# Other places for the SSD and head buffers, and the first weights of each part fetched while the part ahead runs

**Trace summary.** The page is one execution under the profiler, slowest core; times in us unless marked ns, Lnnn a source line. Parts: engine busy times, 40 slices in busy tenths (PEclk is TensorE's granted clock), DMA queues, the critical chain, the costliest instruction groups (busy, mean ns, idle before and its releaser), DMA issues.

```text
span 3043.6 us, 49606 instructions; the slowest of 8 cores (3012.3 to 3043.6 us)
## 1 busy us (share of the span) xinstructions
PE 2542.0 (84%) x14824; PEld 1293.4 (42%) x14824; DVE 1507.6 (50%) x2774; ACT 1538.5 (51%) x2950; POOL 1106.7 (36%) x1608
## 2 busy tenths in 40 slices
PE   1157777599998998999997777769999899799999
PEld 0133333245555553444453333324555555344444
DVE  0037777334443346465473777723444334546654
ACT  0346555248888344245362645534888734434522
POOL 1154444401111555345454444430111255434443
PEclk9578888799999999999998888889999999999999
DMA  9752221410001339586654322131000223956753
GB/s 175 215 112 46 39 36 26 70 36 15 15 9 37 90 68 168 120 144 136 128 118 87 48 36 35 25 69 36 15 16 9 63 70 74 176 106 123 134 107 72
DMA packets 78748, 236.00 MB, mean 78 GB/s; under 512 B 9654, under 2 KB 13878, under 8 KB 77466
## 3 DMA queue, kind: packets, MB, share of 16 engines
q0 software_dynamic: 53056, 158.42, 31.6%
q1 hardware_dynamic: 25436, 74.42, 7.5%
HBM read 369.83 MB, written 21.38 MB: 129 GB/s over the span
## 4 chain that ended last, share of the span: by engine, by line
PE 62%; DVE 10%; DMA 9%; issue 8%; ACT 7%; POOL 2%; another core or an unknown queue 1%; DVEq 0%; POOLq 0%; ACTq 0%; SPq 0%
PE ps L114 54%; PE ps L117 4%; DMA wup<-w_up 4%; PE ps L121 4%; DMA wof<-w_out 3%; ACT agv L124 2%; DMA wv<-w_v 1%; DVE acc L139 1%; DVE yv L127 1%; DVE agv L139 1%; POOL actT L127 1%; DVE acc L127 1%; ACT acc L124 1%; DVE xdt L127 1%
## 5 line engine op out<-in xcount | busy, mean ns | idle before, releaser
L114 PE MATMUL ps<-hT,wup 128*128 128x512 bf16 x2816 | 626.8, 382 | 40.8 <-DMA wup<-w_up 40.7
L139 DVE SCALAR_TENSOR_TENSOR agv<-ps,pfm_sb,agv 128x511 f32<-128x511 f32 x704 | 482.2, 743 | 87.7 <-ACT agv L124 72.8
L114 PEld LDWEIGHTS ps<-hT,wup 128*128 128x128 bf16 x2816 | 275.4, 98 | 379.3 <-issue 61.0
L124 ACT ACTIVATE agv<-ps,pfm_sb 128x512 f32<-128x512 f32 x352 | 268.0, 780 | 236.0 <-POOL actT L127 137.6
L124 ACT ACTIVATE PT<-ps 128x512 bf16<-128x512 f32 (+3 forms) x640 | 317.7, 531 | 70.4 <-PE ps L114 58.6
L127 POOL TENSOR_TENSOR actT<-agv 128x512 bf16<-128x512 f32 x176 | 223.3, 1269 | 308.3 <-ACT agv L124 295.7
L158 POOL TENSOR_SCALAR_AFFINE_SELECT PT<-PT 128x128 bf16<-128x128 bf16 x256 | 73.4, 296 | 684.4 <-ACT PT L124 681.3
L114 PE MATMUL ps<-wdn,actT 128*128 128x512 bf16 x1408 | 309.3, 379 | 1.5 <-POOL actT L127 1.5
L114 PE MATMUL ps<-hT,wqk 128*128 128x512 bf16 x1024 | 264.4, 382 | 40.4 <-DMA wqk<-w_qk 40.4
L127 POOL TENSOR_TENSOR x<-x,tb 128x512 f32<-128x512 f32 x128 | 162.3, 1268 | 320.3 <-DVE tb L127 320.3
L114 PE MATMUL ps<-hT,wx 128*128 128x512 bf16 x768 | 238.4, 466 | 33.3 <-DVE acc L139 19.7
(11 more groups left out here) (182 smaller groups left out, 3979.3 us busy)
## 6 DMA issues: line engine op xcount, KB each, us to landing
wup<-w_up POOLq DMA_DIRECT2D x176, 512.0 KB, 7.0
wx<-w_xbc POOLq DMA_DIRECT2D x96, 256.0 KB, 3.9
x<-x SPq DMA_DIRECT2D x48, 512.0 KB, 4.1
y<-x SPq DMA_DIRECT2D x32, 512.0 KB, 2.6
wa<-w_ada POOLq DMA_DIRECT2D x6, 2048.0 KB, 24.8
wdn<-w_down POOLq DMA_DIRECT2D x22, 512.0 KB, 13.3
wof<-w_out SPq DMA_DIRECT2D x16, 512.0 KB, 4.7
xt<-x SPq DMA_DIRECT2D x16, 512.0 KB, 3.8
```

Source lines behind the costliest of these rows:

```text
L114: return NO_INST if self.h is None else self.h.matmul(out, lhsT=lhsT, rhs=rhs, start=start, stop=stop)
L124: return NO_INST if self.h is None else self.h.activation(out=out, in_=in_, func=func, **kw)
L139: return NO_INST if self.h is None else self.h.scalar_tensor_tensor(out=out, in0=in0, scalar=scalar, in1=in1, op0=op0, op1=op1)
```

**Old kernel.**

| | before |
|---|---|
| time, median of 3 runs | 3038.77 us (3036.43 to 3041.22) |
| the profiled execution's own time | 3045.09 us |
| its span on the slowest core (3012.3 to 3043.6 us over the cores) | 3043.6 us |
| TensorE busy | 2542.0 us, 84% |
| VectorE busy | 1507.6 us, 50% |
| ScalarE busy | 1538.5 us, 51% |
| GpSimd busy | 1106.7 us, 36% |
| mean granted TensorE clock of a core | 0.929 to 0.932 of full speed |
| wqk, a head: KB, median from issue to landing | 512 KB, 5.1 us |
| wv, a half: the same | 1024 KB, 23.8 us |
| wz: the same | 2048 KB, 17.6 us |
| wx, a tile of 128 channels: the same | 256 KB, 3.9 us |
| wdt: the same | 32 KB, 2.9 us |

**Task.**

```python
h = rms_norm(x, norm1_g) * (1 + scale1) + shift1
proj = h @ w_in                                   # q, k, v, z, xbc, dt
q, k = rms_norm(q), rms_norm(k)                   # 8 heads of 128
y_attn = rms_norm(moba_attention(q, k, v))        # own block and top 3 past blocks of 256
xbc = silu(causal_dwconv(xbc, conv_ssm_w, conv_ssm_b))        # width 4
dt = softplus(dt + dt_bias)
y = ssd_chunked(xs * dt, dt * a, bm, cm) + xs * d_skip        # 16 heads of 64, state 128
y_ssm = rms_norm(y * silu(z))                     # per group of 512
x = x + gate1 * (concat(y_attn, y_ssm) @ w_out)
h = rms_norm(x, norm2_g) * (1 + scale2) + shift2
u = causal_dwconv(h @ w_up, conv_w, conv_b)       # width 3, 2 * 2816 channels
x = x + gate2 * ((silu(u_g) * u_val) @ w_down)
```

**Patch.** Buffers take other places, so that some of attention's first weights lie where nothing of the last SSD pair is still needed, and `wx` and `wdt` where the end of the FFN needs nothing. `wv` becomes two tiles, `qT` and `wqk` change places. GpSimd issues `wqk` of head 0, both halves of `wv` and `wqk` of head 1 at the start of the last SSD pair, behind waits for what lay in those places; and `wdt` and the first two `wx` after the last up-projection of the FFN (for the first sequence: ahead of the normalising of its rows). The second `wup` tile is issued within head 7 and no longer in the tail, and both wait for head 7's projections.

```diff
-LAST_HEAD = {2: [("wu", 0)], 14: [("ra", 0)], ...
+LAST_HEAD = {2: [("wu", 0)], 4: [("wu", 1)], 14: [("ra", 0)], ...
@@ tail_order
         for k in range(8):
             yield ("nt", 0, 3, k)
+        yield ("fx", 0)
     yield ("m", 4 * NJ - 1)
@@ pool_ssd_order
+        if p == 7:
+            yield ("qkv", 0)
@@ build, SSD buffers
     r = Room(YR)
+    R = r.ring("R", 2, [128, 2048], BF16)
+    xD = r.ring("xD", 16, [128, 512], BF16)
     wz = r.one("wz", [128, 8, 1024], BF16)
-    wx = r.ring("wx", 3, [128, 8, 128], BF16)
-    wdt = r.one("wdt", [128, 8, 16], BF16)
-    xD = r.ring("xD", 16, [128, 512], BF16)
+    MT = r.ring("MT", 12, [128, 512], BF16)
     BT = r.ring("BT", 2, [128, 2, 512], BF16)
...
     szT = r.ring("sz", 4, [128, 512])
+    naT = r.one("naT", [128, S], BF16)
+    wx = r.ring("wx", 3, [128, 8, 128], BF16)
+    wdt = r.one("wdt", [128, 8, 16], BF16)
     xdt = r.ring("xdt", 2, [128, 1024], BF16)
     xdtt = r.ring("xdtt", 2, [128, 1024], BF16)
-    MT = r.ring("MT", 12, [128, 512], BF16)
     hin = r.one("hin", [128, 1024])
     hinb = r.ring("hinb", 2, [128, 1024], BF16)
-    R = r.ring("R", 2, [128, 2048], BF16)
-    naT = r.one("naT", [128, S], BF16)
@@ build, head buffers
-    wv = r.one("wv", [128, 8, 1024], BF16)
+    wv = r.ring("wv", 2, [128, 8, 512], BF16)
...
-    wq = r.ring("wqk", 2, [128, 8, 2, 128], BF16)
+    qT = r.ring("qT", 2, [128, S], BF16)
     kT0 = r.one("kT", [128, S], BF16)
     r = Room(r.off + KB)
     junk_b = r.one("junk", [128, 1024], BF16)
-    qT = r.ring("qT", 2, [128, S], BF16)
+    wq = r.ring("wqk", 2, [128, 8, 2, 128], BF16)
@@ act_turn
             e.wait_ge(*PS.of("qk1", b, 7, 7).out)
+            e.wait_ge(*PS.of("s1", b, 6, 3, 15).full)
@@ GpSimd
+    def pool_first_x(e, b):
+        e.dma(wdt[:], wdt_d).then_inc(*d_wdt[0].tick(b))
+        for n in range(2):
+            e.dma(wx[n][:], wx_d[n]).then_inc(*d_wx[n].tick(b, n))
+
+    def pool_first_qkv(e, b):
+        e.wait_ge(*PS.of("dec", b, 15, 3).full)
+        e.wait_ge(*PS.of("xp", b, 47).full)
+        e.dma(wq[0][:], wqk_d[0]).then_inc(*d_wq[0].tick(b, 0))
+        e.dma(wv[0][:], wv_d[:, :, 0:512]).then_inc(*d_wv[0].tick(b))
+        e.wait_ge(*PS.of("yd", b, 11, 1).full)
+        e.dma(wv[1][:], wv_d[:, :, 512:1024]).then_inc(*d_wv[1].tick(b))
+        e.dma(wq[1][:], wqk_d[1]).then_inc(*d_wq[1].tick(b, 1))
@@ pool_ssd
-        e.dma(wdt[:], wdt_d).then_inc(*d_wdt[0].tick(b))
-        wx_issue(0)
-        wx_issue(1)
@@ pool_attn
-        wq_issue(0)
-        for half in range(2):
-            e.dma(wv[:, :, half * 512:(half + 1) * 512], wv_d[:, :, half * 512:(half + 1) * 512]).then_inc(*d_wv[half].tick(b))
-        wq_issue(1)
...
             elif kind == "wu":
-                e.wait_ge(*PS.of("s1", b, 6, 3, 15).full)
-                wup_issue(e, b, 0)
+                e.wait_ge(*PS.of("qk1", b, 7, 7).full)
+                wup_issue(e, b, s[1])
@@ pool_tail
-        for i in range(1, NWU - 1):
+        for i in range(2, NWU - 1):
             wup_issue(e, b, i)
...
+            elif kind == "fx":
+                e.wait_ge(*PS.of("up", b, 4 * NJ - 1, 1).full)
+                pool_first_x(e, b + 1)
@@ gpsimd_program
             if b == 0:
+                pool_first_x(e, b)
                 for q4 in range(4):
                     pool_norm(e, b, 0, q4, lambda tt: xts[tt % 4][:], xn_a)
```

More of the change, by code:

```diff
@@ L199, in side_units @@
     return at
-LAST_HEAD = {2: [("wu", 0)], 14: [("ra", 0)], 22: [("ra", 1)], 34: [("ra", 2)], 36: [("t", 0)], 39: [("t", 1)]}
+LAST_HEAD = {2: [("wu", 0)], 4: [("wu", 1)], 14: [("ra", 0)], 22: [("ra", 1)], 34: [("ra", 2)], 36: [("t", 0)], 39: [("t", 1)]}
 for _j, _k in enumerate((10, 18, 30)):
@@ L921, in pe_attn @@
                 for k in range(8):
-                    i = e.mm(u.t[:], hT[:, k, tt * 128:(tt + 1) * 128], wv[:, k, half * 512:(half + 1) * 512], k == 0, k == 7)
+                    i = e.mm(u.t[:], hT[:, k, tt * 128:(tt + 1) * 128], wv[half][:, k, :], k == 0, k == 7)
                 i.then_inc(*u.filled)
@@ L1633, in pool_ssd @@
                 wx_issue(c)
+            elif kind == "qkv":
+                pool_first_qkv(e, b)
             elif kind == "wz":
```

**Effect.** The edit saved 1.3% of the run time.

| | before | after |
|---|---|---|
| time, median of 5 runs | 3038.77 us | 3002.63 us |
| median of the undisturbed runs (4 and 3) | 3037.64 us | 2998.18 us |
| ratio of the undisturbed runs | | 0.9868, 95% interval 0.9847 to 0.989 |
| span of the profiled execution, slowest core | 3043.6 us | 3000.9 us |
| spans over the cores | 3012.3 to 3043.6 us | 2979.2 to 3000.9 us |

The change saves 39.5 us, 1.3%.

What follows compares the result with a forecast made beforehand. The prediction took TensorE's waits for four weight tiles, 73.0 us together, as more than the change can give back. 3038.8 less 36 (attention) less 6 (SSD start) plus 1 (DMA issues) gave about 2998 us, range 2986 to 3012.

Steps and rivals of the forecast that it cites:

- The q/k start: Attention start, first sequence: with wqk in place the meeting still stands, so 12.4 us gained of TensorE's 20.3 us wait.
- The wv term: Attention start: TensorE's waits for wv, 7.4 us in the first sequence and 3.5 us in the second, go as well.
- The SSD start: Start of SSD: dt chain gains nothing, only xbc projections start earlier; 3 us per sequence, 6 of 21.7 us of waits.
- The costs: GpSimd's four DMA issues in the last SSD pair and three ahead of the FFN's last product: 1 us for both.
- The slower outcome that was named: Last SSD pair: weight fetches hold GpSimd up, every SSD ends some 20 us later, about 3040 us; no separate chance given.

**Why the prediction was right, and where its sum was off.**

**The cause.** The first attention weights are fetched while the last SSD pair runs, so TensorE starts attention as soon as the engines have met. With this part of the change alone the kernel took 3011.4 us, 0.9885 of before (0.9848 to 0.9923), and the median core was 28.0 us shorter; with only wdt and the first two wx fetched ahead the ratio was 0.998 (0.9956 to 1.0004), and with only the new layout 0.9978 (0.9954 to 1.0003). The whole change gave 0.9868 (0.9847 to 0.989), that is 39.5 us on the slowest core, where the forecast was 41, and 34.0 us on the median core.

**The q/k start was right.** The prediction took 12.4 us off the 20.3 us wait for wqk, since the meeting stays. From the last z to the first q/k product the median core went from 19.55 to 7.65 us, and from 19.60 to 7.65 in the second sequence: 11.9 and 11.95 us. What is left is the meeting, as on core 3 of the kernel after:

```profile
563.00 1.36 POOL L136 TENSOR_SCALAR y<-yv,sstat 128x512 bf16<-128x512 f32 x2 [0.17 <-POOL sstat L127]
565.00 0.41 SPq L162 DMA_DIRECT2D wout<-scr_wout  x1
565.10 1.85 POOL L155 MEMSET nmT<- 128x1024 bf16 x2 [0.74 <-POOLq L1930]
565.28 5.29 PE L114 MATMUL ps<-hT,wqk 128*128 128x512 bf16 x16 [6.79 <-POOLq L1930]
```

GpSimd's last two steps on y end at 564.36, and 0.92 us later TensorE runs. Two smaller errors offset each other here: the prediction allowed 2.0 us from GpSimd's last work to TensorE's start, and it read the wait on the core with the longest one (20.27 us; the median of the cores is 18.7).

**The wv term was over-sized for the median core.** The prediction counted waits for wv of 7.4 and 3.5 us, read on the one core that the profile shows, the slowest. Over the eight cores before the change the waits for wv add up to 3.1 to 10.9 us, median 4.4; that core was the extreme one. The step from the first q/k to the first v product gave 3.95 and 2.0 us. A gain that the prediction did not count makes up for some of it: the second standstill ahead of v also cost clock. The stretches that hold the first v products, in the kernel before (core 7) and after (core 1; each the slowest), with TensorE, its weight loads, VectorE, ScalarE and GpSimd busy, then the granted clock, DMA share and GB/s:

```profile
597.50:605.00 7.50, 7.44 (x26) 3.03 (x27) 0.00 (x0) 1.21 (x3) 0.00 (x0) 0.73 0.99 159
```

```profile
579.00:585.00 6.00, 6.00 (x30) 2.69 (x29) 0.00 (x0) 2.01 (x4) 0.00 (x0) 1.00 0.69 265
```

After a wait of 7.4 us the v products began at the lower of the two clock levels (0.73 in the mean; 24 products took 7.33 us); without the wait they run at the full 2.4 GHz, 24 in 5.34 us. The slow start that follows the meeting now falls on the q/k products alone. The median step from the first to the last v product fell by 1.6 us in the first sequence, and not at all in the second (67.3 us in both kernels). On the median core attention gave 31.4 us where 36 were forecast, and the mis-sized term is wv. From the slowest core before to the slowest after, the pair that sets the time, the same steps fell by 37.2 us, 9.4 of them between the first q/k and the first v product: there the forecast was near, and the prediction had read the core that counts.

**The SSD start: right in size by the steps, and two limits stand behind it.** The forecast was 6 us of 21.7 us of waits, because VectorE clears R and hin ahead of the dt chain and the later wx fetches share the queue with wz. Both are there, with a third thing that the prediction left out. The start of the first SSD part, core 1 of the kernel after:

```profile
198.46 2.11 DVE L155 MEMSET da<- 128x512 f32 x4 [0.35 <-DVEq L1930]
198.52 3.38 PE L114 MATMUL ps<-wdt,hT 128*128 128x16 bf16 x128 [1.33 <-DVEq L1930]
...
199.31 0.55 POOL L162 DMA_DIRECT2D wz<-w_z  x1
...
205.01 0.91 DVE L155 MEMSET hin<- 128x1024 f32 x1 [0.16 <-issue]
205.84 0.36 DVE L127 TENSOR_TENSOR dtr<-ps,pbc_sb 128x256 f32<-128x256 f32 x1
...
210.97 0.67 PE L114 MATMUL ps<-da_tok,tri_f 128*128 128x256 f32 x2 [3.92 <-DVE da_tok L127]
...
211.93 0.58 POOL L162 DMA_DIRECT2D wx<-w_xbc  x1
...
216.73 1.89 PE L114 MATMUL ps<-hT,wx 128*128 128x512 bf16 x8 [2.05 <-DMA wx<-w_xbc]
```

And the same place before, core 7:

```profile
195.07 2.11 DVE L155 MEMSET da<- 128x512 f32 x4 [0.35 <-DVEq L1914]
...
197.50 0.56 POOL L162 DMA_DIRECT2D wz<-w_z  x1
...
202.45 0.36 DVE L127 TENSOR_TENSOR dtr<-ps,pbc_sb 128x256 f32<-128x256 f32 x1
...
208.54 0.58 POOL L162 DMA_DIRECT2D wx<-w_xbc  x1
...
217.25 3.57 PE L114 MATMUL ps<-hT,wx 128*128 128x512 bf16 x8 [5.94 <-DMA wx<-w_xbc]
```

Counted from VectorE's first clear, dtr comes after 7.38 us in both, so the dt chain gained nothing. In a kernel that clears R and hin behind the first steps of this chain, its third step, dt_tok, came 2.6 us earlier (8.7 us for 11.3), so the clears do hold it.

The product that waits for the fourth wx tile comes after 22.2 us before and 18.3 after, and that shift is the gain. Before, this fetch lands 1.2 to 2.0 us behind wz on all eight cores in the first sequence. After, wz goes out 0.85 us behind the clear and not 2.43, with three fetches fewer ahead of it, and takes 15.2 us where it took 17.6 (slowest cores). But it is no longer alone in holding the fourth tile: GpSimd issues that fetch 13.5 us behind the clear in both kernels, after its two selects on R, which the prediction left out. On core 3 of the kernel after, where the clears begin at 196.48, wz (first two lines) has landed at 210.2 and the fourth tile (the others) lands only at 215.1:

```profile
L162 POOL DMA_DIRECT2D wz<-w_z x1: 545/545/545, 197.3 to 197.3; - x1
...
DMA to landing us min/median/max: 12.9/12.9/12.9
```

```profile
L162 POOL DMA_DIRECT2D wx<-w_xbc x1: 577/577/577, 210.0 to 210.0; - x1
...
DMA to landing us min/median/max: 5.1/5.1/5.1
```

The rest of what TensorE no longer waits for wdt and wx it waits for da_tok (3.9 us) and for the next wx.

Three kernels with GpSimd's and VectorE's lists in another order bear this out. With the wx fetches ahead of the selects, the fourth tile was issued some 6 us earlier but landed only 0.7 us earlier (17.4 us for 18.1, medians), now 1.2 to 1.5 us behind wz on all eight cores; the wait for wx went, and that for da_tok rose to 6.9 us, as the selects now met the dt chain. With the clears later instead, the wait for da_tok was still 2.9 us. With both, and the selects last, the wait for da_tok fell to 1.3 us and one of 5.02 us for wx appeared (core 3), again behind wz. None was over 0.7 us quicker to the first z product. So the selects and wz each hold the fourth tile to nearly the same time, and taking the selects away leaves wz. That a later wz would free the start was not tried.

In sum, the start after the meeting gave about 4.4 us in the first sequence (1.15 us in the step from dt to z, and 3.2 us less of waiting ahead of the dt products, 4.54 to 1.33 us) and 3.4 us in the second (9.05 to 5.80 us into dt, and 0.15), about 7.8 us where 6 were forecast. The time shows less of it: the kernel with only these fetches ahead has the ratio of the one with the layout alone (0.998 and 0.9978), and its median core is no shorter; on top of the attention fetches they took the median core from 2792.6 to 2786.6 us.

**The costs.** The prediction gave 1 us to the new DMA issues. The FFN steps are 1.5 and 1.85 us longer. The six other kernels with the new layout show 0.4 to 2.9 us, 1.3 us in the mean, so a small cost is likely; which part of the change carries it stays open, and so does whether it is more than spread. The slower outcome that was named, an SSD part 20 us longer because GpSimd is held up in its last pair, did not come: the four issues of the last pair take 2.97 us of GpSimd in all, and from the first to the last z product the median core took 287.85 us before and 288.05 after.

**A term that nobody counted.** On some cores the meeting now waits for a prefetch that nothing needs yet. On core 1 of the kernel after, TensorE idles 9.43 us, not 6.79 as on core 3, and GpSimd 3.40, not 0.74. These are GpSimd's wqk fetches there, and the times to landing on core 1 and, below, on core 3:

```profile
L162 POOL DMA_DIRECT2D wqk<-w_qk x2: 552/598/643, 545.6 to 548.0; - x2
...
DMA to landing us min/median/max: 7.0/16.3/25.6
```

```profile
DMA to landing us min/median/max: 5.6/13.7/21.8
```

On core 1 the fetch for head 1, issued at 548.0, lands at 573.56, and GpSimd goes on at 574.03. On core 3 it lands at 563.3, ahead of GpSimd's own end at 564.36, and costs nothing. The five kernels that fetch the attention weights ahead have 80 such meetings on their eight cores: in 65 GpSimd goes on 0.73 to 0.75 us behind its last work, and in the 15 in which the last fetch landed late, 0.46 to 0.47 us behind the landing. In the kernel after it cost 1.1 to 2.7 us on 3 of 8 cores in the first sequence, the slowest core among them.

**What to carry to other kernels.**

Where all engines meet between two stages, the first weights of the next stage are worth fetching ahead of the meeting, and the gain is the wait less what the meeting costs by itself, not the whole wait. Size such terms on the slowest core and on the others too: here the slowest had by far the longest waits for wv (10.9 us, median 4.4), so the two give different sums. Of several waits in a start-up chain, the one that goes exposes the next, here da_tok, and then the fetch behind a 2 MB one; look for the event whose time does not move (the issue behind the selects, the landing of wz) before counting a wait as gained. A fetch that is not yet needed can still delay the meeting that it crosses, if it lands late.

**What the runs showed of the hardware.**

- VectorE's element-wise steps with two inputs in SBUF stand still while GpSimd runs a select: 0.42 us became 2.04 us beside one select, and 3.93 us across two selects in a row, with no turn in between (up to 4.60 us where the step began 0.33 us ahead of the first select). The Trainium skill, "SBUF — State Buffer", section "Who interferes with whom", says that a VectorE instruction with two SBUF inputs contends with a GpSimd instruction that reads SBUF and that the loser blocks fully. By that section the traces agree: da_tok ended at 211.49 us, 0.2 us behind the middle of two selects that run from 209.20 to 213.35.
- A drain of GpSimd, with which it joins a meeting, appears to last until the DMAs that it issued have landed: it went on 0.46 to 0.47 us behind the last landing in 15 meetings (573.56, then 574.03 us, in one), and 0.73 to 0.75 us behind its own last work in the 65 where the landings were earlier. This is read from times that fall together; no kernel changed it alone.
- A fetch of 256 KB that takes 3.8 us in the median took 10.0 and 11.4 us where 2 MB had been issued on the same queue 6 us before, and landed 1.2 to 1.5 us behind those 2 MB.
